# The mixing stage of a bidirectional encoder layer: other order of the projections, of the convolution's taps and of the first weight splits

## The edit

- The first four units of the mixing stage are loaded at the start of the last but one down product (before: of the last), and split at steps 32 to 35 (before: 39 to 42); the one ScalarE square root ahead of them, with its table load, is at step 36 (before: 43).
- The own units a and c of all heads come right after q, f, b of head 0; q, f, b of heads 1, 2 and 3 come after them (before: heads 2 and 3).
- Taps: 3 in each of the q units and 2 in each of the f and b units of heads 1 to 3 (21, before 18); between the big units 12, 21, 34 and 36 (before 9, 19, 36 and 42).
- In the part of head 3 the sum over channels comes two steps later, after the head's second group and the state of head 2; the last group lies between it and the variance; `keys` of head 3 comes after the second gate unit.
- F = OLB * sigmoid + LB of the own f and b units is made by ScalarE (before: by VectorE).

```diff
--- before.py
+++ after.py
@@ -77,8 +77,8 @@
-FIRST_UNITS = [(kind, i) for i in (0, 1) for kind in "qfb"] + [(kind, i) for i in range(HEADS) for kind in "ac"]
-FIRST_UNITS += [(kind, i) for i in (2, 3) for kind in "qfb"]
+FIRST_UNITS = [(kind, 0) for kind in "qfb"] + [(kind, i) for i in range(HEADS) for kind in "ac"]
+FIRST_UNITS += [(kind, i) for i in (1, 2, 3) for kind in "qfb"]
 BIG_UNITS = [(kind, 0) for kind in "123"] + [(kind, i) for i in range(1, HEADS) for kind in "v123"]
 UNITS = [("v", 0)] + FIRST_UNITS + BIG_UNITS + [("g", i) for i in range(HEADS)]
 NUNITS = len(UNITS)
@@ -93,19 +93,21 @@
 BIG_ROWS = (0, 2, 4, 7, 8)
 REC_STAGES = len(LEVELS) + 2
-BETWEEN = [[("rec", s)] for s in range(3, REC_STAGES)] + [
-    [("own_out", 0)], [("conv_mean", 0), ("head_squares", 0)], [("conv_var", 0)]]
-TAPS_AT = [(3, 3, 3), (6, 6, 7), (12, 12, 12), (22, 20, 0)]
+BETWEEN = [[("rec", s)] for s in range(3, REC_STAGES)]
+TAPS_AT = [(4, 4, 4), (7, 7, 7), (12, 12, 10), (12, 12, 12)]
 PLAN = [("big", (0, 0)), ("big", (0, 1)), ("row_sums", 0), ("big", (0, 2)), ("own_v", 0), ("spread_r", 0), ("big", (0, 3))]
 PLAN += [("own", n) for n in range(1, len(FIRST_UNITS) + 1)] + [("pairs", 0)]
 PLAN += [("group", LAST[0] - 2), ("rec", 0), ("taps", TAPS_AT[0][0]), ("group", LAST[0] - 1), ("turn", 0), ("taps", TAPS_AT[0][1]),
          ("group", LAST[0]), ("turn_last", 0), ("rec", 1), ("taps", TAPS_AT[0][2])]
-for _i, _v in list(enumerate(VALUE))[1:]:
+for _i, _v in ((1, VALUE[1]), (2, VALUE[2])):
     PLAN += [("big", (_v, 0)), ("big", (_v, 1)), ("keys", _i - 1)] + ([("rec", 2)] if _i == 1 else []) + [("own_v", _v)] + BETWEEN[3 * _i - 3] * (_i > 1)
     PLAN += [("taps", TAPS_AT[_i][0]), ("big", (_v, 2))] + BETWEEN[0] * (_i == 1) + [("big", (_v, 3)), ("taps", TAPS_AT[_i][1]), ("group", _v + 1)]
     PLAN += [("turn", LAST[_i - 1])] + BETWEEN[3 * _i - 2] + [("group", _v + 2), ("turn", _v), ("state", _i - 1)]
     PLAN += [("group", _v + 3), ("taps", TAPS_AT[_i][2]), ("turn_last", _v)] + BETWEEN[3 * _i - 1]
-PLAN += [("own", GATE[0]), ("keys", HEADS - 1), ("swish", 0), ("own", GATE[1]), ("own", GATE[2]), ("conv_low", 0), ("own", GATE[3]),
+PLAN += [("big", (VALUE[3], 0)), ("big", (VALUE[3], 1)), ("keys", 2), ("own_v", VALUE[3]), ("taps", TAPS_AT[3][0]), ("big", (VALUE[3], 2)), ("own_out", 0),
+         ("big", (VALUE[3], 3)), ("taps", TAPS_AT[3][1]), ("group", LAST[3] - 2), ("turn", LAST[2]), ("taps", TAPS_AT[3][2]),
+         ("group", LAST[3] - 1), ("turn", VALUE[3]), ("state", 2), ("conv_mean", 0), ("head_squares", 0), ("group", LAST[3]), ("turn_last", VALUE[3]),
+         ("own", GATE[0]), ("conv_var", 0), ("own", GATE[1]), ("swish", 0), ("keys", 3), ("own", GATE[2]), ("own", GATE[3]), ("conv_low", 0),
          ("turn", LAST[-1]), ("out_conv", (0, 2)), ("state", HEADS - 1), ("head_gate", 0), ("out_conv", (2, 3)),
          ("own_out", 1), ("out_conv", (3, 5)), ("head_squares", 1), ("out_conv", (5, KD)), ("head_gate", 1), ("out_heads", 0), ("out_heads", 1)]
@@ -123,11 +125,11 @@
         SMALL.append((_what, _n))
 SMALL_AT = {x: n for n, x in enumerate(SMALL)}
 BIG_AT = {n: k for k, n in enumerate(BIG)}
-TAPS_IN = {n: 3 for n in range(len(FIRST_UNITS) - 5, len(FIRST_UNITS) + 1)}
+TAPS_IN = {n: 3 if UNITS[n][0] == "q" else 2 for n in range(len(FIRST_UNITS) - 8, len(FIRST_UNITS) + 1)}
 assert sum(TAPS_IN.values()) + sum(sum(x) for x in TAPS_AT) == HEADS * TAPS
-UNITS_EARLY = {39: 0, 40: 1, 41: 2, 42: 3}
-ROOT_EARLY = 43
+UNITS_EARLY = {32: 0, 33: 1, 34: 2, 35: 3}
+ROOT_EARLY = 36
 FFN_STEPS = [[(x, m) for x in "GU"] * (m < NF) + [("D", m - 1)] * (m > 0) for m in range(NF + 1)]
@@ -642,7 +644,7 @@
                     if u == STARTS[1]:
                         sp.wait_ge(sums_out[0], 16 * 6)
                         sp.wait_ge(sums_out[1], 16 * 5)
-                    if u == STARTS[NDOWN - 1]:
+                    if u == STARTS[NDOWN - 2]:
                         for n in range(ZSLOTS):
                             sp.dma_start(S_RAW[slot_of(n)][:], weights(n)).then_inc(slot_in[slot_of(n)], 16)
                     by_f = lambda v: v[:, 0:len(fs) * len(ds) * P].rearrange("p (c n) -> p c n", c=len(fs))
@@ -1374,7 +1376,9 @@
                 s = OWN + 32 if kind == "c" else OWN
                 ins = nc.scalar.activation(ZS[:, n % 2, 0:s], ZT[:, n % 2, 0:s], ACT.Sigmoid)
                 if kind in "fb":
-                    ins = nc.scalar.activation((AF if kind == "f" else AB)[:, i, 0:OWN], ZT[:, n % 2, 0:OWN], ACT.Sigmoid, scale=-1.0)
+                    F, A, v = (FF, AF, i) if kind == "f" else (FB, AB, HEADS + i)
+                    own_step(nc.scalar.activation(A[:, i, 0:OWN], ZT[:, n % 2, 0:OWN], ACT.Sigmoid, scale=-1.0))
+                    ins = nc.scalar.activation(F[:, i, 0:OWN], ZS[:, n % 2, 0:OWN], ACT.Identity, scale=OLB[:, v:v + 1], bias=LB[:, v:v + 1])
                 ins.then_inc(own_acted, 1)
             def act_gates(i):
@@ -2055,8 +2059,7 @@
                 if kind == "g":
                     return stt(GS[:, i, :], z[:, 0:OWN], COL[:, HGN + i:HGN + i + 1], sig[:, 0:OWN], ALU.mult, ALU.mult)
                 if kind in "fb":
-                    F, A, v = (FF, AF, i) if kind == "f" else (FB, AB, HEADS + i)
-                    ts(F[:, i, 0:OWN], sig[:, 0:OWN], OLB[:, v:v + 1], LB[:, v:v + 1], ALU.mult, ALU.add)
+                    A, v = (AF, i) if kind == "f" else (AB, HEADS + i)
                     return ts(A[:, i, 0:OWN], A[:, i, 0:OWN], OLB[:, v:v + 1], None, ALU.mult)
                 if kind == "c":
                     tt(GLU[:, i, PAD:PAD + OWN], GA[:, 0:OWN], sig[:, 0:OWN], ALU.mult)
@@ -2193,7 +2196,7 @@
                     if n != GATE[0]:
                         finish_own(n - 1)
                     take_own(n)
-                    if n > 1 and n != GATE[0] and n + 2 < NUNITS:
+                    if n > 1 and n + 2 < NUNITS:
                         low(n + 2)
                     taps(TAPS_IN.get(n, 0))
                     if n == UNITS.index(("a", 0)):
@@ -2232,7 +2235,6 @@
                     root = CSQ[:, 0, :]
                     dve.wait_ge(*full((what, 0)))
                     ts(root, small_bank((what, 0))[:, 0:OWN], 1.0 / W, LN_EPS, ALU.mult, ALU.add).then_inc(free((what, 0))[0], 1)
-                    low(GATE[2])
                     dve.wait_ge(conv_root, 1)
                     own_step(nc.vector.reciprocal(root, root))
                     tt(COUT[:], COUT[:], over_heads(root), ALU.mult).then_inc(conv_normed, 1)
```

## The program it belongs to

```python
def encoder_trunk(x, ...):                        # x: 1 x 256 or 1 x 1024 tokens, 1024 wide; 16 meta tokens ahead
    h = concatenate([meta, x])
    h = h + 0.5 * swiglu(rmsnorm(h, ffn1_norm), ffn1_w_gate, ffn1_w_up, ffn1_w_down)      # D_FF = 2816
    h = h + token_mixing(rmsnorm(h, mix_norm), w_in, ...)
    h = h + 0.5 * swiglu(rmsnorm(h, ffn2_norm), ffn2_w_gate, ffn2_w_up, ffn2_w_down)
    return rmsnorm(h, final_norm)[:, N_META:]

def token_mixing(u, w_in, lb, ...):
    z = u @ w_in                                  # columns: q, f, b, v, g (4 heads x 128 each), conv a and c (512 each)
    q = silu(z_q);  v = z_v
    logf = logaddexp(log(lb), log1p(-lb) + log_sigmoid(f_logits))   # F = lb + (1 - lb) * sigmoid(z)
    k = -expm1(logf)                              # (1 - lb) * sigmoid(-z)
    o = gla_chunk_scan(q, k, v, logf)             # both directions, summed
    hg_out = o * rsqrt(mean(o * o) + RMS_EPS) * hg_norm * silu(z_g)
    glu = z_a * sigmoid(z_c)
    c = depthwise_conv(glu, conv_w, conv_b)       # 31 taps
    c = silu(layernorm(c, conv_ln_g, conv_ln_b))
    return concatenate([hg_out, c]) @ w_out
```

## The kernel as it stood

| what | before |
|---|---|
| time, median of 3 runs | 1141.32 us (1139.41 to 1144.41) |
| the profiled execution, its own time | 1140.68 us |
| its span (core 1, the slowest) | 1138.9 us |
| spans of the cores 0 to 7 | 1137.0, 1138.9, 1121.3, 1125.9, 1137.4, 1136.5, 1124.5, 1121.9 us |
| mean granted TensorE clock, cores 0 to 7 | 0.960, 0.956, 0.985, 0.984, 0.961, 0.959, 0.982, 0.985 |
| TensorE matmul busy | 1100.8 us, 97% of the span |
| VectorE busy / ScalarE busy | 886.6 us (78%) / 492.2 us (43%) |
| chain that ended last | PE 85%, DVE 10%, ACT 3% |
| one split, low part (128x1024, DVE) / high part (ACT) | 1.218 us / 1.051 us |

### Profiler output for the unedited kernel

One profiled execution on the slowest core, in us unless ns is written; L12 is line 12 of the kernel. 1 busy time (PEld: TensorE's weight loads), 2 busy tenths in 40 slices (PEclk: granted clock), 3 DMA queues, 4 the chain that ended last, 5 costly groups with the idle time before them and its releaser, 6 DMA issues.

```text
span 1138.9 us, 20240 instructions; the slowest of 8 cores (1121.3 to 1138.9 us)
## 1 busy us (share of the span) xinstructions
PE 1100.8 (97%) x8234; PEld 1067.4 (94%) x8234; DVE 886.6 (78%) x1371; ACT 492.2 (43%) x811; POOL 208.7 (18%) x288
## 2 busy tenths in 40 slices
PE   5999999999999999999999999999999799999997
PEld 5989999999999999999999998998898789999995
DVE  4998999899999999846665575687798476867784
ACT  5843224232232323443433455455443464755553
POOL 0011333424344343532212102000000000000000
PEclk8999999999999999999999998998999768888999
DMA  9536465667796966999766825562121254766760
GB/s 273 165 103 200 145 187 176 206 193 190 159 228 144 228 139 171 241 280 288 221 184 193 261 62 111 167 199 79 57 60 53 69 173 160 232 200 201 221 187 28
DMA packets 65564, 194.61 MB, mean 171 GB/s; under 512 B 9552, under 2 KB 15712, under 8 KB 65472
## 3 DMA queue, kind: packets, MB, share of 16 engines
q1 hardware_dynamic: 36592, 113.30, 32.7%
q0 software_dynamic: 28880, 80.02, 26.7%
HBM read 149.06 MB, written 41.61 MB: 167 GB/s over the span
## 4 chain that ended last, share of the span: by engine, by line
PE 85%; DVE 10%; ACT 3%; issue 1%; DMA 1%; SPq 0%; DVEq 0%; ACTq 0%
PE PS L853 38%; PE PS L889 17%; PE PS L1085 7%; PE PS L920 4%; PE PS L953 3%; PE PS L1087 3%; PE PS L1038 2%; DVE COUT L2166 2%; PE PS L938 2%; DVE S_LOW L2017 1%; PE PS L982 1%; PE PS L1099 1%; PE PS L1100 1%; PE PS L1107 1%; PE PS L1105 1%
## 5 line engine op out<-in xcount | busy, mean ns | idle before, releaser
L853 PE MATMUL PS<-XB,AW 128*128 128x260 f32 x2624 | 403.9, 284 | 14.3 <-DVE XB L1689 8.7
L853 PEld LDWEIGHTS PS<-XB,AW 128*128 128x128 f32 x2624 | 353.0, 190 | 16.4 <-issue 9.3
L2017 DVE TENSOR_TENSOR S_LOW<-S_RAW,S_HIGH 128x1024 fp32r<-128x1024 f32 x114 | 138.3, 1218 | 8.1 <-ACT S_HIGH L1353 8.1
L889 PE MATMUL PS<-XB,WH 128*128 128x260 f32 x896 | 143.8, 282 | 0.2 <-DVE XB L1842 0.2
L853 PE MATMUL PS<-HR,AW 128*128 128x260 f32 x704 | 142.5, 284 | 0.0
L1353 ACT ACTIVATE S_HIGH<-S_RAW 128x1024 fp32r<-128x1024 f32 x114 | 119.0, 1051 | 33.8 <-DMA S_RAW<-in_w_in 31.5
L889 PEld LDWEIGHTS PS<-XB,WH 128*128 128x128 f32 x896 | 122.7, 188 | 0.4 <-DVE XB L1842 0.4
L1085 PE MATMUL PS<-X,S_HIGH 128*128 128x384 f32 x352 | 110.3, 381 | 0.0
L853 PEld LDWEIGHTS PS<-HR,AW 128*128 128x128 f32 x704 | 109.6, 190 | 0.0
L1234 ACT ACTIVATE AW<-AR 128x512 fp32r<-128x512 f32 x76 | 47.8, 631 | 136.8 <-PE PS L853 132.4
L1776 DVE TENSOR_TENSOR AW<-AR,AW 128x512 fp32r<-128x512 f32 x76 | 99.9, 1316 | 8.3 <-ACT AW L1234 8.3
(11 more groups left out here) (328 smaller groups left out, 2222.5 us busy)
## 6 DMA issues: line engine op xcount, KB each, us to landing
operand_P<-QT POOLq DMA_DIRECT2D x110, 260.0 KB, 3.3
S_RAW<-in_w_in SPq DMA_DIRECT2D x40, 512.0 KB, 4.2
XBF<-operand_P POOLq DMA_DIRECT2D x56, 260.0 KB, 5.5
AR<-in_ffn_w_up SPq DMA_DIRECT2D x22, 512.0 KB, 5.0
QRT<-in_ffn_w_down POOLq DMA_DIRECT2D x11, 1024.0 KB, 12.3
down_sum<-DSM POOLq DMA_DIRECT2D x11, 1024.0 KB, 7.4
S_RAW<-in_ffn_w_gate SPq DMA_DIRECT2D x22, 512.0 KB, 4.6
S_RAW<-in_ffn_w_up SPq DMA_DIRECT2D x22, 512.0 KB, 4.7
```

The lines of the kernel that those rows point to most:

```text
L853: mm = nc.tensor.matmul(PAIR[bank_of(n)][:, q, 0:qw], w[:, slot, kk * P:(kk + 1) * P], x[:, q * qw:(q + 1) * qw], start=first, stop=kk == ...
L889: mm = nc.tensor.matmul(bank[:, q, 0:qw], wt[:, slot, col:col + P], x[:, q * qw:(q + 1) * qw], start=opens, stop=last and wt is WL)
L2017: tt(S_LOW[s][:], S_RAW[s][:], S_HIGH[s][:].bitcast(F32), ALU.subtract).then_inc(unit_low, 1)
```

## On the chip

The edit saved 2.5% of the run time.

| | before | after | ratio |
|---|---|---|---|
| first comparison, median of 4 executions each | 1140.47 us | 1112.44 us | 0.9747 (0.9718 to 0.9777) |
| second comparison, made later, median of 15 and 6 executions | 1133.77 us | 1116.9 us | 0.9851 (0.9828 to 0.9875) |

The ratios leave out executions in which all four cores of one die had a lower clock than those of the other. The first comparison shows 28 us, the second 17 us, and the rest of this document is about that difference: some 16 us are there in both comparisons, and the other 11 to 13 us of the first comparison go with a lower clock that four cores of the kernel before had in its profiled execution and none of the kernel after.

The account below looks back on a forecast made before the run. TensorE, busy 97% of the span, was taken to bound the kernel, so only its waits and lost clock could be won: 11 us from the terms and 4 us from the clock, giving 1126 us, range 1111 to 1138 us.

Parts of the forecast that it names:

- The wait for the taps: Ahead of the sum over channels: TensorE's longest wait, 6.8 us for the last tap, would go; 6.5 us taken off.
- The new waits: Around the last keys, which now come behind the variance and a gate unit: 2 us given back.
- The end of the down products: The 2.0 us wait for the sum of squares goes: 2 us, and 2 us more for matmuls at half clock.
- The clock term: At the end of the down products: 2 us, because matmuls after the wait ran at half clock for some 6 us.
- The own units: F leaves VectorE, f and b units have one tap fewer: 1.5 us, and 1 us of the wait for KS.
- The step that failed: the clock: Behind the 7 us hole four slow cores end 11 to 17 us later; without it 4 us likeliest, up to 14 us.

## Afterwards

### Why the prediction was right in its direction and wrong in one reason

**The main cause.** TensorE is the engine that the kernel waits for, and the change took away waits of TensorE and time at half clock behind them: 15 to 17 us. Core by core, counting only undisturbed cores (a mean granted clock of 0.972 or more, so no long stretch at a lower one), the median span fell from 1123.2 to 1107.8 us in the first comparison (15.4 us) and from 1125.2 to 1109.7 us in a second (15.5 us), in which the kernel before took 1133.77 us and the kernel after 1116.9 us, ratio 0.9851 (0.9828 to 0.9875). The gain is in two items. TensorE sat idle for 44.0 to 46.6 us on the four undisturbed cores of the kernel before and for 33.5 to 35.3 us on the eight of the kernel after, 10.7 us less on average (its waits for other engines behind 600 us fell from 20.8 to 22.5 us to 10.0 to 12.5 us). And it spent less time at 0.50 (1.2 GHz): with the loss of clock in each us weighed by how busy TensorE was in it, this cost 12.6 to 14.3 us before and 3.8 to 12.0 us after, 5.2 us less on average. Together 15.9 us, against 15.2 us between the mean spans of the same cores. The other 11 to 13 us of the 28 us of the first comparison are a stretch at a granted clock of 0.81 that lay on four cores of the kernel before and on none of the kernel after. The part that the prediction named for it, the hole of 6.8 us ahead of the sum over channels, is neither needed for that stretch nor enough to bring it.

**The wait for the taps: right, and a little larger than its term.** The forecast took off 6.5 us for the 6.8 us in which TensorE waited for the last tap. The wait is 0 after. With the last 20 taps simply left out of the kernel before, undisturbed cores gained 9.1 us, and a hole of about 7 us (6.6 to 7.2 us on the eight cores) put into the kernel after cost 8 to 10 us: such a wait costs its length and 1 to 3 us of half clock (on core 2 before, the clock stood at 0.50 for some 6 us behind the wait, from 887 to 893 us). The new order does not drop work, it moves it: from the sum over channels to the first matmul of the output projection it was 36.9 us on core 2 before and is 26.8 us on core 4 after (profiled executions), while from the first matrix of the recurrence to the sum it stayed at 112 to 117 us, though the hole is out of it, since one group, the turned values and one state lie there now.

**The new waits: sized from the wrong core.** The forecast gave 2 us back for the keys that come later. At the gate units and the start of the output projection TensorE waits for 5.2 to 7.8 us in all on the eight cores after. But the four undisturbed cores of the kernel before had 6.0 to 8.0 us there; only the four cores at 0.81, one of which was the one read, had 2.4 to 4.4 us (a slower TensorE comes later to the same results). Net, nothing was given back. The new end and the new spread of taps put alone into the kernel before brought 7.3 us, where the forecast had 4.5 us (6.5 us less 2 us).

**The end of the down products: right.** Forecast 4 us, 2 of wait and 2 of clock. The early loads and the earlier square root alone took the wait away and brought 3.4 us. The clock term is the weak half: without any wait the clock fell to 0.50 for 2 to 4 us between 698 and 707 us on cores 3, 4, 5 and 7 of the kernel after, behind matmuls of one column.

**The own units: right in kind, too small.** Forecast 2.5 us for the units over the core's own tokens, from F on ScalarE and fewer taps. The kernel after with the old end put back is 8.2 us faster than the kernel before on undisturbed cores; take off the 3.4 us of the early loads (measured on another chip), and some 4.8 us are left for the order of the units, the taps in them and F on ScalarE. From the sum of squares to the first matrix of the recurrence it took 73.6 to 73.9 us on cores 2, 3 and 7 before, and 70.8 to 72.5 us on four cores of after. The three were not run apart, so which of them brings it is not shown.

**The step that failed: the clock.** The forecast was that the four slow cores, 11 to 17 us behind the others, were paying for the 6.8 us hole, and that 4 us (up to 14) would come back with it. The stretch of 160 us at 0.81 on these cores does not hang on the hole. It was at 896 to 1056 us in one execution of the kernel before, and at 84 to 240 us, on cores 4 and 5, in the kernel after with its old end put back, 650 us ahead of that kernel's hole. A hole of 6.6 to 7.2 us put into the kernel after was followed by 0.50 for some us on all eight cores of the profiled execution and then by 1.00, on none by 0.81, and four of its five executions had no core disturbed. With the last 20 taps left out, and no hole, three of four executions still had cores at a mean clock of 0.947 to 0.965. And in the second comparison the kernel before, with its hole, ran 12 of 15 times with no core disturbed. The stretch lay on the profiled execution of before, whose time the other three share (1139.41 to 1144.41 us), and on none of the first four of after. The terms without the clock came to 11 us where undisturbed cores gained 15.4 us: 2 us were given back for new waits where nothing was, the own units were put some 2 us too low and the wait for the taps 1 to 3 us too low. That the point of 1126 us, 15 us under before, is so near the 15 to 17 us of these cores is luck: the 4 us expected from the clock of the slow cores stand in for what the other terms lacked. The measured 1112.44 us lies 14 us below the point, close to the low end of 1111 us, by a stretch that the forecast had seen and linked to the wrong cause.

**What stays open.** What calls up the lower clock is not known. In the profiled execution of the kernel before, it began on all four cores within 2 us of each other (895 to 897 us), a few us after the hole; that may be chance or a hint that a return from half clock can be one occasion among others, and no run decides it. On one chip cores were disturbed in 12 of 13 executions of the kernel before, in 10 of 10 with the old end put back into the kernel after, in 3 of 4 with only the new end, in 3 of 4 without the last taps, but in 1 of 5 of the kernel after with a hole. That is a difference that so few executions hardly make by chance if each is independent of the others, so some other part of the change, or several together, may make the stretch rarer, and then a share of the 11 to 13 us would belong to the change after all; the kernel after without a hole was not run on that chip. In executions without a trace the stretch is inferred from the mean clock of a core.

### What to carry to other kernels

Before sizing a change, compare cores of one execution: where some are 15 us behind the others at another mean clock, read waits and spans from the undisturbed ones and treat the rest as chance until it has been seen in a second set of executions. Where an engine waits for a long run of small instructions of another, look in its program order for work that doesn't need them; a hole of 7 us filled was worth its length and 1 to 3 us of clock here.

### What the runs showed of the hardware

- A third level of the granted clock, 0.81, held for about 156 to 160 us at a time and then left, on pairs of cores (0 and 1 with 4 and 5 in one execution, 4 and 5 alone in another). It began once at 81 us and once at 895 to 897 us. Between 84 and 240 us core 4, at 0.81, issued 1165 matmuls of 260 columns where core 0, at 1.00, issued 1293: 10% fewer at a clock 19% lower. The six cores that had it ended 13 to 20 us behind the median of the cores of their execution that had not. The Trainium skill, "TensorE: Matmul & The Clock Gate", Part 1, names a level of 13/16 (81.2%) as a peak-current limit, which "takes the whole die" there once a third core runs dense matmuls and stays while the load lasts. The level agrees with these traces. The rest doesn't: in one execution all eight cores had run matmuls for some 880 us, at 1.00 nearly throughout, before it came; in both traces it took two cores of a die and left the other two at 1.00 (in some executions without a trace all four cores of a die had a low mean clock, such as 0.951 to 0.959); and it ended after some 160 us under the same load (core 1 was busy 40.00 of the 40.00 us behind its end). The measurement decides here.
- The clock fell to 0.50 behind 18 matmuls of one column each, which count as 2.08 us of busy TensorE, with no wait ahead of them in the profile: on core 3 of the kernel after, the 18 matmuls and the windows around them:
```profile
697.30 2.08 PE L811 MATMUL PS<-ones,T 128*16 128x1 f32 x18
...
690.00:698.00 8.00, 8.00 (x54) 7.56 (x54) 5.94 (x6) 3.25 (x4) 0.54 (x1) 1.00 0.43 115
698.00:702.00 4.00, 4.00 (x22) 3.85 (x22) 1.82 (x6) 1.58 (x3) 1.36 (x2) 0.69 0.29 87
702.00:706.00 4.00, 4.00 (x27) 3.93 (x25) 0.00 (x0) 0.00 (x0) 4.00 (x7) 0.89 1.52 270
```
  Cores 0, 1, 2 and 6 did the same work and stayed at 1.00; cores 4, 5 and 7 fell as core 3 did.
